# Output projection and cross query: 128-column operand of high and low parts, sample row on VectorE, low weights on GpSimd

## The chip, the cores and the metric

The kernel runs on the eight cores of one Trainium2 chip, the same program on each: core c computes 64 rows of the prompt and one sample row of its own, and the cores exchange nothing. The time is that of the slowest core, in microseconds (us). The five engines of a core are TensorE (PE in the profile, its weight loads PEld), VectorE (DVE), ScalarE (ACT), GpSimd (POOL) and SyncE (SP, which issues the loads of the weights here). Each runs its own queue in order, and they meet through semaphores.

## The reference, cut to what matters

One decoder layer, all of it in f32. The input projection and the two mixers (RWKV-7 and differential attention) come first; their output `y` is 2048 wide. What follows is what this document is about:

```python
x = x + y @ lp['w_o']                                   # output projection
h = _rmsnorm(x, lp['norm_cross_g'])
q = (h @ w_cq).reshape(b, t, 4, 512) * 512 ** -0.5      # cross query
s = jnp.einsum('bthe,bmhe->bhtm', q, mk)                # mk = memn @ w_ck, 256 memory tokens
p = jax.nn.softmax(s, axis=-1)
x = x + jnp.einsum('bhtm,bmhe->bthe', p, mv).reshape(b, t, 2048) @ w_co   # mv = memn @ w_cv
hf = _rmsnorm(x, lp['norm_ffn_g'])
x = x + (silu(hf @ w_gate) * (hf @ w_up)) @ w_down      # 5632 hidden columns
return _rmsnorm(x, final_norm_g)
```

The sample row attends to cached keys and values of its own instead of `mk` and `mv`. `mk` and `mv` are outputs too.

## The kernel before, in words

Weights come in blocks of 128 x 2048 f32 (1 MB). After the input projection and the scan there are 212 of them, in an order that a function writes out, `post_blocks`: 16 blocks each of w_ck (`mk`), w_o (`wo`), w_cv (`mv`) and w_cq (`cq`), mixed with one another, then 16 of w_co, 88 of w_gate and w_up, 44 of w_down. We call the first 64 of them the projection stage.

Precision is kept by splitting. ScalarE copies a block into the rounded type f32r (`W.hi`, its output is called post_high), VectorE subtracts that from the block (`W.lo`, post_low, written over the raw block), and TensorE multiplies high by high, high by low and low by high. The activations are split in the same way (act_hi, act_lo). For a `wo` or `cq` block k, the function `rows` takes the 65 rows (64 of the prompt and the sample's) of activation tile k as the stationary operand and streams the four 512-column quarters of the weights past it, three times: 12 matmuls, which add into PSUM banks 0 to 3. An `mk` block is 48 matmuls of 256 columns, an `mv` block 24 of 512 columns.

What sets the order. SP loads block i when the block that had its place before is used up; six places serve the start of the stage and a seventh is added at block 12. There are four high tiles, so ScalarE makes the high part of block i when block i-4 is used. VectorE works in a loop over i: it first takes what block i produced out of PSUM (`memory_key`, `memory_values`, the residual sum `add_to_x`), and then makes the low part of block i+3. GpSimd has nothing to do in this stage. After `wo` 15 the sums go to x (line 1596); TensorE turns x (`transposed`, behind `mv` 4), VectorE multiplies by the gain and ScalarE and VectorE split the result (`split`), which is the operand of the `cq` blocks. After the last `cq` block VectorE scales q with the root of the mean square, TensorE turns it, and the scores (line 1881) follow. SP issues the load of block 67 when the scores are done (`KEYS_FROM`), since it lies on the place of the keys.

## Time and profile before

| | |
|---|---|
| median of 3 runs | 1560.51 us (1550.96 to 1575.89) |
| the profiled execution | 1553.28 us, span of its slowest core (1) 1551.5 us |
| spans of the eight cores | 1539.5 to 1551.5 us, granted clock 0.965 to 0.974 |
| busy on core 1 | PE 93%, PEld 72%, DVE 61%, ACT 47%, POOL 7% |
| loaded and stored by DMA | 312.97 MB, 202 GB/s over the span |
| the projection stage | 777.6 to 1057.4 us |

The profile is one execution, on the slowest core. A busy share is a mean over stages with different limits, so each stage is read by itself. A matmul's length in the timeline is longer than its distance to the next, since they overlap: four matmuls that are listed with 1.08 us start 0.23 us after one another. The chain of waits that the profile follows back from the end names the load of the weights (15% of the span) and TensorE's lines (30%).

### The profile page before, as it was taken

How to read it: one execution, taken by the hardware profiler on the slowest of the kernel's cores; microseconds unless marked ns; L12 is line 12 of the kernel's file. 1: busy time of each engine (PE TensorE's matmuls, PEld its weight loads, DVE VectorE, ACT ScalarE, POOL GpSimd, SP SyncE). 2: the span in 40 equal slices, each digit the busy share in tenths (PEclk: the TensorE clock that was granted, in tenths of full speed). 3: DMA queues.
4: the chain of work that ended last, by engine and by line, in shares of the span. 5: the costliest groups of instructions: out<-in, count | busy, mean ns of one | idle time of the engine just before them, and what ended most of it. 6: DMA issues, size and time to landing. Idle time of an engine off the chain costs nothing.

```text
span 1551.5 us, 26880 instructions; the slowest of 8 cores (1539.5 to 1551.5 us)
## 1 busy us (share of the span) xinstructions
PE 1439.8 (93%) x11928; PEld 1113.7 (72%) x11928; DVE 946.5 (61%) x1031; ACT 723.4 (47%) x695; POOL 104.6 (7%) x110
## 2 busy tenths in 40 slices
PE   5899999999999859999899999998989999999997
PEld 4799999999998538888798887764545555555553
DVE  5533332354544556777675555564878878787776
ACT  5432222222211455555454444354667666666665
POOL 0100000000000622334100000000000000000000
PEclk9899999899999769999999999999989999999999
DMA  8144212533331960000178686688999999999994
GB/s 271 61 157 159 71 71 82 122 124 123 113 125 49 285 200 13 3 3 4 59 255 278 243 293 220 215 283 300 323 336 340 339 343 341 343 335 344 334 345 163
DMA packets 52971, 312.97 MB, mean 202 GB/s; under 512 B 7268, under 2 KB 11508, under 8 KB 18678
## 3 DMA queue, kind: packets, MB, share of 16 engines
q1 hardware_dynamic: 48216, 294.47, 55.8%
q0 software_dynamic: 4640, 16.79, 3.4%
q8 instruction: 94, 1.54, 0.4%
q14 instruction: 21, 0.17, 0.0%
HBM read 305.42 MB, written 5.81 MB: 201 GB/s over the span
## 4 chain that ended last, share of the span: by engine, by line
PE 30%; DMA 15%; DVE 3%; ACT 2%; issue 1%; DVEq 0%; ACTq 0%
DMA post_raw<-w 15%; PE ps L1750 9%; PE ps L1940 6%; PE ps L1813 6%; PE ps L1828 6%; DVE post_low L231 2%; ACT post_high L227 1%; PE ps L1881 1%; PE ps L1898 0%; PE ps L1773 0%; DVE q_tokens L1700 0%; DVE x_tokens L1596 0%; PE ps L1849 0%; PE ps L1783 0%; DVE gate_sigmoid L1726 0%
## 5 line engine op out<-in xcount | busy, mean ns | idle before, releaser
L231 DVE TENSOR_TENSOR post_low<-post_raw,post_high 128x2048 fp32r<-128x2048 f32 x212 | 482.2, 2289 | 117.5 <-ACT post_high L227 116.7
L227 ACT ACTIVATE post_high<-post_raw 128x2048 fp32r<-128x2048 f32 x212 | 404.4, 1916 | 262.4 <-DMA post_raw<-w 140.4
L231 DVE TENSOR_TENSOR in_low<-in_raw,in_high 128x2048 fp32r<-128x2048 f32 x50 | 114.5, 2292 | 202.3 <-ACT in_high L227 202.3
L644 PE MATMUL ps<-h_hi,in_high 128*128 128x256 f32 (+2 forms) x1072 | 220.3, 286 | 17.0 <-DVE h_lo L519 15.5
L644 PE MATMUL ps<-h_hi,in_low 128*128 128x256 f32 (+2 forms) x1072 | 220.9, 286 | 0.0
L644 PE MATMUL ps<-h_lo,in_high 128*128 128x256 f32 (+2 forms) x1072 | 219.1, 285 | 0.0
L227 ACT ACTIVATE in_high<-in_raw 128x2048 fp32r<-128x2048 f32 x50 | 95.7, 1915 | 262.9 <-DMA in_raw<-w 262.9
L644 PEld LDWEIGHTS ps<-h_hi,in_high 128*128 128x128 f32 x1072 | 170.7, 193 | 19.6 <-DVE in_low L231 17.4
L644 PEld LDWEIGHTS ps<-h_hi,in_low 128*128 128x128 f32 x1072 | 168.2, 192 | 6.5 <-issue 6.5
L644 PEld LDWEIGHTS ps<-h_lo,in_high 128*128 128x128 f32 x1072 | 168.2, 192 | 0.0
L1940 PE MATMUL ps<-post_high,act_hi 128*65 128x512 f32 x352 | 98.9, 403 | 12.2 <-DVE post_low L231 9.4
L1940 PE MATMUL ps<-post_high,act_lo 128*65 128x512 f32 x352 | 97.3, 399 | 0.0
L1940 PE MATMUL ps<-post_low,act_hi 128*65 128x512 f32 x352 | 97.1, 398 | 0.0
L1184 PE MATMUL ps<-inverse 64*64 64x64 f32 x2560 | 92.6, 222 | 4.5 <-ACT inverse L994 2.2
L1184 PEld LDWEIGHTS ps<-inverse 64*64 64x64 f32 x2560 | 82.4, 136 | 13.9 <-ACT inverse L994 6.2
L1940 PEld LDWEIGHTS ps<-post_high,act_hi 128*65 128x65 f32 x352 | 44.3, 137 | 55.6 <-DVE post_low L231 22.8
L1813 PE MATMUL ps<-mem_hi,post_high 128*128 128x256 f32 x256 | 73.3, 286 | 0.0
L1940 PEld LDWEIGHTS ps<-post_low,act_hi 128*65 128x65 f32 x352 | 48.4, 137 | 34.6 <-issue 1.6
L1940 PEld LDWEIGHTS ps<-post_high,act_lo 128*65 128x65 f32 x352 | 48.2, 137 | 34.4 <-issue 1.2
L1813 PE MATMUL ps<-mem_lo,post_high 128*128 128x256 f32 x256 | 72.7, 284 | 0.0
L1813 PE MATMUL ps<-mem_hi,post_low 128*128 128x256 f32 x256 | 72.5, 283 | 0.0
L1750 PE MATMUL ps<-post_high,hidden_hi 128*65 128x512 f32 x176 | 49.1, 401 | 6.8 <-DVE post_low L231 6.4
(319 smaller groups left out, 1958.2 us busy)
## 6 DMA issues: line engine op xcount, KB each, us to landing
post_raw<-w SPq DMA_DIRECT2D x212, 1024.0 KB, 24.4
in_raw<-w SPq DMA_DIRECT2D x50, 1024.0 KB, 5.6
k_v_lora<-xt SPq DMA_DIRECT2D x4, 1028.0 KB, 15.2
mem<-memt SPq DMA_DIRECT2D x1, 2048.0 KB, 8.9
mk_o<-mem_keys SPq DMA_DIRECT2D x1, 2048.0 KB
cached_mem_keys<-mkc SPq DMA_DIRECT2D x1, 2048.0 KB, 15.3
cached_mem_values<-mvc SPq DMA_DIRECT2D x1, 2048.0 KB, 21.2
mv_o<-mem_values SPq DMA_DIRECT2D x1, 2048.0 KB
```

Source lines behind the costliest of these rows:

```text
L227: act.activation(self.hi_of(i), self.raw_of(i), ACT.Copy).then_inc(self.hi_done, 1)
L231: dve.tensor_tensor(self.lo_of(i), self.raw_of(i), self.hi_of(i).bitcast(f32), ALU.subtract).then_inc(self.lo_done, 1)
L644: mm = pe.matmul(ps[:, 2 * (turn[i] % 2) + s, 0:m], wt[:, k * 128:k * 128 + 128], at[:, k, a:a + m], start=(n == 0), stop=(n == len(steps) ...
L1184: mm = pe.matmul(ps[rows, 4 * q + b, n * CH:n * CH + CH], sl[rows, left, j, :], sl[rows, right, j, :], start=True, stop=True)
L1750: mm = pe.matmul(ps[T, banks[n], :], at[:, k, 0:NTOK], wt[:, n * 512:n * 512 + 512], start=(first and y == 0), stop=(last_ and y == 2))
L1813: mm = pe.matmul(ps[:, mem_bank("mk", n), 0:MEM], wt[:, k * 128:k * 128 + 128], mem[:, k, :], start=(k == 0 and y == 0), stop=(k == KT - 1 ...
L1828: mm = pe.matmul(ps[:, mem_bank("mv", n // 4) + m, :], mem[:, 4 * (n % 4) + k, m * 128:m * 128 + 128], wt[:, k * 512:k * 512 + 512], start ...
L1881: mm = pe.matmul(ps[cols, h // 2, h % 2 * MEM:h % 2 * MEM + MEM], qT[:, 4 * h + e, cols], keys[:, 4 * h + e, :], start=(e == 0), stop=(e = ...
L1940: mm = pe.matmul(ps[T, 2 * (n % 2) + c // 4, :], at[:, c % 4 * 4 + k, 0:NTOK], wt[:, k * 512:k * 512 + 512], start=(c % 4 == 0 and y == 0 ...
```

## The change

Four things are altered, all in the projection stage.

1. For `wo` and `cq` the high and low parts of the 64 prompt rows lie side by side in one tile, act_hi_lo. A new function `stacked` multiplies all 128 columns by the high weights (four matmuls, which give the high rows and the low rows in 128 partitions) and the 64 high columns by the low weights (four matmuls into the first 64 partitions): 8 matmuls for 12. The two halves are added afterwards.
2. The sample's row leaves TensorE: `sample_step` lets VectorE multiply the raw block with the sample's column and add it to a running sum, two instructions of 128 x 1024 a block. TensorE then sums over the partitions: four products with a column of ones for x (`sample_row`), sixteen of one column each for q.
3. The low part of these 32 blocks is made by GpSimd (`lo_by_pool`), after VectorE has read the raw block.
4. `post_blocks` writes another order: after five `mk` come five times `wo`, `wo`, `mk`, then six times `wo`, `mk`; then four `mv`; then twelve times `cq`, `mv`; then four `cq`.

What hangs on these: the residual sum for x is 12 additions instead of 4 (`first_sum`), the turning of x stands behind `mv` 0 and the split at `mv` 1, and q is copied from PSUM unscaled, two quarters by VectorE and two by ScalarE, and turned and halved by plain f32 products with a double identity (32 products for 16 transposes). The root is given to the softmax instead (`pos`, `opp`).

```diff
@@ post_blocks
     b = [("mk", n) for n in range(5)]
-    b += [y for n in range(11) for y in (("wo", n), ("mk", 5 + n))]
-    b += [y for n in range(5) for y in (("wo", 11 + n), ("mv", n))] + [("mv", n) for n in range(5, 8)]
-    b += [y for n in range(3) for y in (("cq", n), *(("mv", m) for m in range(8 + 3 * n, min(11 + 3 * n, KT))))]
-    return b + [("cq", n) for n in range(3, KT)]
+    b += [y for n in range(5) for y in (("wo", 2 * n), ("wo", 2 * n + 1), ("mk", 5 + n))]
+    b += [y for n in range(10, KT) for y in (("wo", n), ("mk", n))] + [("mv", n) for n in range(4)]
+    b += [y for n in range(12) for y in (("cq", n), ("mv", 4 + n))]
+    return b + [("cq", n) for n in range(12, KT)]
@@ Weights
+    def lo_by_pool(self, pool, i):
+        pool.wait_ge(self.hi_done, i + 1)
+        pool.wait_ge(self.raw_read, 2 * self.order(i) + 2)
+        pool.tensor_tensor(self.lo_of(i), self.raw_of(i), self.hi_of(i).bitcast(f32), ALU.subtract).then_inc(self.lo_done_pool, 1)
...
+            @block.gpsimd
+            def _(pool):
+                for i in W.pooled:
+                    W.lo_by_pool(pool, i)
@@ VectorE
+                def sample_step(i):
+                    kind, n = seq[i]
+                    s = W.order(i)
+                    dve.wait_ge(W.landed[W.slot[i]], 16 * W.uses[i])
+                    for y in range(2):
+                        src = W.raw_of(i)[:, 1024 * y:1024 * y + 1024]
+                        if n == 0:
...
+                            ins = dve.tensor_scalar(s_sum[y][:, :], src, s_col[:, 0, :], None, ALU.mult)
+                        else:
+                            dve.wait_ge(W.raw_read, 2 * s - 1 + y)
+                            ins = dve.scalar_tensor_tensor(s_sum[y][:, :], src, s_col[:, n, :], s_sum[y][:, :], ALU.mult, ALU.add)
+                        ins.then_inc(W.raw_read, 1)
...
+                def first_sum():
+                    dve.wait_ge(x_in, 16)
+                    dve.wait_ge(PF.sem, PF.at("xs"))
+                    row = slice(CH, CH + 1)
+                    for b in B4:
+                        cs = slice(512 * b, 512 * b + 512)
+                        step(dve.tensor_tensor(x[row, cs], ps[32 * b:32 * b + 1, 6, :], x[row, cs], ALU.add), f"x1s_{b}")
+                    for y, rows in (("x1h_", AA), ("x1_", BB)):
+                        for b in B4:
...
+                            step(dve.tensor_tensor(x[AA, cs], ps[rows, OUT[1][b], :], x[AA, cs], ALU.add), f"{y}{b}")
@@ VectorE, the loop
-                    if seq[i] == ("wo", KT - 1):
-                        dve.wait_ge(x_in, 16)
-                        add_to_x(1, i + 1)
-                    if seq[i] == ("mv", 4):
-                        split(1, "g_cross", lambda b: 6 + b % 2)
-                        mean_square(1)
+                    if seq[i] == ("wo", KT - 1):
+                        first_sum()
                     if i + 3 < CO:
-                        W.lo(dve, i + 3)
+                        prepare_block(i + 3)
...
-                for b in B4:
-                    step(dve.tensor_scalar(q_tok[T, 512 * b:512 * b + 512], ps[T, b, :], rs(1), XD ** -0.5, ALU.mult, ALU.mult), f"q{b}")
+                for b in (0, 2):
+                    step(dve.tensor_copy(q_tok[:, 512 * b:512 * b + 512], ps[:, b, :]), f"q{b}")
@@ TensorE
+                def stacked(i, k):
+                    pe.wait_ge(W.hi_done, i + 1)
+                    def high():
+                        for n in range(4):
+                            mm = pe.matmul(ps[:, n, :], act2[:, k, :], W.hi_of(i)[:, n * 512:n * 512 + 512],
+                                           start=(k == 0), stop=(k == KT - 1))
+                        return mm
+                    def low():
+                        W.need_lo(pe, i)
+                        for n in range(4):
+                            mm = pe.matmul(ps[AA, n, :], act2[:, k, 0:CH], W.lo_of(i)[:, n * 512:n * 512 + 512], start=False, stop=False,
+                                           skip_group_check=True)
+                        return mm
+                    for part in (low, high) if k == KT - 1 else (high, low):
+                        mm = part()
+                    mm.then_inc(W.used, 1)
...
-                need(VM, "v3")
-                transposed(lambda k: q_tok[T, k * 128:k * 128 + 128], lambda b: need(VF, f"q{b}"), "qt")
+                for b in B4:
+                    need(AF if b % 2 else VF, f"q{b}")
...
+                    for e in range(4):
+                        k = 4 * b + e
+                        pe.matmul(ps[:, QT_BANK[b], e * OWN:e * OWN + CH], q_tok[:, k * 128:k * 128 + 128], C("ident2"), start=True, stop=True)
+                        mm = pe.matmul(ps[:, QT_BANK[b], e * OWN + CH:e * OWN + NTOK], s_sum[k // 8][:, k % 8 * 128:k % 8 * 128 + 128],
+                                       C("ones")[:, 0:1], start=True, stop=True)
```

How the queues move. On VectorE, in the stretch where `wo` and `mk` alternate, before (post_low is the low part of a block, the numbers are places of blocks):

```order
L231 TENSOR_TENSOR post_low_9199<-post_raw_9198,post_high_9216 128x2048
L1584 TENSOR_TENSOR mem_keys<-ps,rstd_mem 128x256
L231 TENSOR_TENSOR post_low_9201<-post_raw_9200,post_high_9217 128x2048
L231 TENSOR_TENSOR post_low_9203<-post_raw_9202,post_high_9218 128x2048
L1584 TENSOR_TENSOR mem_keys<-ps,rstd_mem 128x256
```

and with the change, one round of `wo`, `wo`, `mk`:

```order
L1646 SCALAR_TENSOR_TENSOR sample_sum_9240<-post_raw_9198,sample_col,sample_sum_9240 128x1024
L1646 SCALAR_TENSOR_TENSOR sample_sum_9241<-post_raw_9198,sample_col,sample_sum_9241 128x1024
L1646 SCALAR_TENSOR_TENSOR sample_sum_9240<-post_raw_9200,sample_col,sample_sum_9240 128x1024
L1646 SCALAR_TENSOR_TENSOR sample_sum_9241<-post_raw_9200,sample_col,sample_sum_9241 128x1024
L1619 TENSOR_TENSOR mem_keys<-ps,rstd_mem 128x256
L234 TENSOR_TENSOR post_low_9203<-post_raw_9202,post_high_9218 128x2048
```

Each low part of a `wo` block has become two halves of a sample sum, with two operands in SBUF (the raw block and the running sum). The low parts themselves stand on GpSimd's queue, one behind the other, with their two waits:

```order
L243 TENSOR_TENSOR post_low_9205<-post_raw_9204,post_high_9217 128x2048 [waits post_raw_read,post_hi_done]
L243 TENSOR_TENSOR post_low_9195<-post_raw_9194,post_high_9218 128x2048 [waits post_raw_read,post_hi_done]
L243 TENSOR_TENSOR post_low_9199<-post_raw_9198,post_high_9216 128x2048 [waits post_raw_read,post_hi_done]
L243 TENSOR_TENSOR post_low_9201<-post_raw_9200,post_high_9217 128x2048 [waits post_raw_read,post_hi_done]
L243 TENSOR_TENSOR post_low_9205<-post_raw_9204,post_high_9219 128x2048 [waits post_raw_read,post_hi_done]
```

There are 32 such rows, and none before them in this stage. On TensorE two neighbouring blocks of w_o now read

```order
L1838 MATMUL ps<-post_high_9217,act_hi_lo 128x512 x4
L1845 MATMUL ps<-post_low_9205,act_hi_lo 64x512 x4
L1838 MATMUL ps<-post_high_9218,act_hi_lo 128x512 x4
L1845 MATMUL ps<-post_low_9195,act_hi_lo 64x512 x4
```

where before one block was

```order
L1750 MATMUL ps<-post_high_9217,act_hi 65x512 x4
L1750 MATMUL ps<-post_high_9217,act_lo 65x512 x4
L1750 MATMUL ps<-post_low_9205,act_hi 65x512 x4
```

so a block is 8 matmuls for 12, and the second four wait for GpSimd.

## Rows read from the trace of the kernel before

**Rows 1.** Busy time by stretch: engines with instruction counts, granted clock, DMA share, GB/s.
```profile
813.00:909.00 96.00, 96.00 (x675) 83.17 (x674) 54.85 (x35) 43.96 (x23) 0.00 (x0) 1.00 0.73 256
...
1136.00:1405.00 269.00, 257.54 (x1090) 143.96 (x1091) 218.62 (x127) 180.09 (x116) 0.00 (x0) 0.98 1.00 340
```

**Rows 2.** Timeline of PE, first matmuls of blocks: start us, length us, instruction.
```profile
813.43 1.08 PE L1750 MATMUL ps<-post_high,act_hi 128*65 128x512 f32 x4
...
816.20 0.28 PE L1813 MATMUL ps<-mem_hi,post_high 128*128 128x256 f32 x1
...
821.94 1.09 PE L1750 MATMUL ps<-post_high,act_hi 128*65 128x512 f32 x4
...
943.23 0.62 PE L1828 MATMUL ps<-post_high,mem_hi 128*128 128x512 f32 x2
...
951.37 0.71 PE L1828 MATMUL ps<-post_high,mem_hi 128*128 128x512 f32 x2
...
962.65 0.63 PE L1828 MATMUL ps<-post_high,mem_hi 128*128 128x512 f32 x2
...
968.27 1.07 PE L1750 MATMUL ps<-post_high,act_hi 128*65 128x512 f32 x4
```

**Rows 3.** Groups of DVE by shape, from 777 us on: busy, mean ns, idle before.
```profile
L231 DVE TENSOR_TENSOR post_low<-post_raw,post_high 128x2048 fp32r<-128x2048 f32 x212 | 482.2, 2289 | 117.5 <-ACT post_high L227 116.7
...
L1741 DVE SCALAR_TENSOR_TENSOR x_tokens<-x_tokens,token_cols,g_final 65x1024 f32<-65x1024 f32 x1 | 1.3, 1280 | 0.0
L1697 DVE TENSOR_TENSOR act_lo<-y_mixed,act_hi 128x1056 fp32r<-128x1056 f32 x1 | 1.3, 1252 | 0.0
```

**Rows 4.** Timeline of POOL, squares of the keys, while DVE adds others.
```profile
35.06 1.11 POOL L349 TENSOR_TENSOR keys_values<-keys_values 128x514 f32<-128x514 f32 x1 [33.04 <-ACT keys_values L413]
36.62 1.30 POOL L349 TENSOR_TENSOR keys_values<-keys_values 128x514 f32<-128x514 f32 x1 [0.45 <-ACT keys_values L413]
```

**Rows 5.** DVE at line 349: one instruction, then all nine (min/median/max ns).
```profile
36.83 1.64 DVE L349 TENSOR_TENSOR keys_values<-keys_values 128x514 f32<-128x514 f32 x1
...
L349 DVE TENSOR_TENSOR keys_values<-keys_values x9: 694/1402/1644, 35.1 to 44.8; 128x514 f32<-128x514 f32 x9
```

**Rows 6.** DVE at line 1123, two SBUF operands (min/median/max ns).
```profile
L1123 DVE TENSOR_TENSOR inverse<-inverse,cn x16: 424/426/833, 595.5 to 755.0; 128x256 f32<-128x256 f32 x16
```

**Rows 7.** Groups of POOL by shape over the whole span.
```profile
L955 POOL TENSOR_TENSOR state_v<-rhs,state_v 64x512 f32<-64x512 f32 x14 | 19.2, 1374 | 97.7 <-ACT rhs L994 97.2
...
L976 POOL TENSOR_TENSOR mem_sq_sum<-mem_sq_sum,mem_sq 128x256 f32<-128x256 f32 x15 | 10.9, 726 | 1.2
L973 POOL TENSOR_TENSOR mem_sq<-mem 128x256 f32<-128x256 f32 x15 | 9.2, 617 | 1.2
...
L2029 POOL MEMSET const-uint8-127<- 128x1 uint8 x1 | 0.1, 119 | 0.0
```

**Rows 8.** Timeline of DVE: low part of wo 0; first residual sum and split.
```profile
805.57 2.29 DVE L231 TENSOR_TENSOR post_low<-post_raw,post_high 128x2048 fp32r<-128x2048 f32 x1 [0.30 <-ACT post_high L227]
...
944.21 2.47 DVE L1596 TENSOR_TENSOR x_tokens<-ps,x_tokens 65x512 f32<-65x512 f32 x4
...
949.23 0.43 DVE L1603 TENSOR_TENSOR act_gained<-ps,vt 128x260 f32<-128x260 f32 x1 [0.35 <-PE ps L1763]
...
957.69 0.16 DVE L1615 RECIPROCAL token_cols<-token_cols 65x1 f32<-65x1 f32 x1 [1.53 <-ACT token_cols L1469]
```

**Rows 9.** Timeline of PE: eight plain f32 products, later the end of the projections.
```profile
768.48 2.49 PE L1849 MATMUL ps<-sample_state,step_keys 128*128 128x64 f32 x16 [0.83 <-DVE step_keys L1619]
...
1056.50 1.08 PE L1750 MATMUL ps<-post_low,act_hi 128*65 128x512 f32 x4
...
1061.03 0.64 PE L1881 MATMUL ps<-mem_keys,cross_q_T 128*32 128x256 f32 x2
```

**Rows 10.** Longest wait of the DMA queue SP, 1057 to 1100 us; then its next issue.
```profile
SPq L221 <- PE ps L1881: 22.4, 1, 22.4
...
1069.29 0.80 SPq L221 DMA_DIRECT2D post_raw<-w  x2
```

More of the change, by code:

```diff
@@ L182, with __init__ @@
 class Weights:
[L185 removed]
+    def __init__(self, nc, sem, name, w, first, n, room, slots, highs, high_room=None, width=BLK, joins=(), pooled=()):
         self.w, self.first, self.n, self.highs = w, first, n, highs
+        self.pooled = pooled
         order = list(range(slots - len(joins)))
@@ L231, in lo, with order, need_lo @@
         dve.tensor_tensor(self.lo_of(i), self.raw_of(i), self.hi_of(i).bitcast(f32), ALU.subtract).then_inc(self.lo_done, 1)
+    def order(self, i):
+        return sum(m in self.pooled for m in range(i))
+    def lo_by_pool(self, pool, i):
+        pool.wait_ge(self.hi_done, i + 1)
+        pool.wait_ge(self.raw_read, 2 * self.order(i) + 2)
+        pool.tensor_tensor(self.lo_of(i), self.raw_of(i), self.hi_of(i).bitcast(f32), ALU.subtract).then_inc(self.lo_done_pool, 1)
+    def need_lo(self, pe, i):
+        if i in self.pooled:
+            pe.wait_ge(self.lo_done_pool, self.order(i) + 1)
+        else:
+            pe.wait_ge(self.lo_done, i + 1 - self.order(i))
 def flat(a):
@@ L1352, in decoder_kernel @@
         scol = room("token_cols", [128, 4, 8])
+        s_col = room("sample_col", [128, KT, 1])
         assert room.at <= lora_at
+        s_sum = [nc.alloc_sbuf_tensor_at(f"sample_sum{s}", [128, 1024], f32, offset=at_) for s, at_ in enumerate((mem_small, tmp_at))]
         g2_in = sem("gate_up_in")
@@ L1458, in split_hi @@
                     act.wait_ge(VF.sem, VF.at(f"g{n}_{b}"))
-                    act.activation(four(ah, b), four(tmp, b), ACT.Copy).then_inc(AF.next(f"h{n}_{b}"), 1)
+                    to, src = (act2[:, 4 * b:4 * b + 4, 0:CH], tmp[:, 4 * b:4 * b + 4, 0:CH]) if n == 1 else (four(ah, b), four(tmp, b))
+                    act.activation(to, src, ACT.Copy).then_inc(AF.next(f"h{n}_{b}"), 1)
                 def root_set(n):
@@ L1502, in _ @@
                         W.hi(act, i + 3)
+                act.wait_ge(W.used, CO)
+                for b in (1, 3):
+                    act.activation(q_tok[:, 512 * b:512 * b + 512], ps[:, b, :], ACT.Copy).then_inc(AF.next(f"q{b}"), 1)
                 act.wait_ge(state_out, 48)
@@ L1505, in _ @@
                     act.wait_ge(PF.sem, PF.at(f"qt{b}"))
-                    act.activation(four(qT, b), quad(4 + b), ACT.Copy).then_inc(AF.next(f"qt{b}"), 1)
+                    act.activation(four(qT, b), quad(QT_BANK[b]), ACT.Copy).then_inc(AF.next(f"qt{b}"), 1)
                 W.hi(act, CO)
@@ L1604, in split @@
                         dve.wait_ge(AF.sem, AF.at(f"h{n}_{b}"))
-                        step(dve.tensor_tensor(four(al, b), four(tmp, b), four(ah, b).bitcast(f32), ALU.subtract), f"l{n}_{b}")
+                        to, src, high = (four(al, b), four(tmp, b), four(ah, b))
+                        if n == 1:
+                            to, src, high = act2[:, 4 * b:4 * b + 4, CH:], tmp[:, 4 * b:4 * b + 4, 0:CH], act2[:, 4 * b:4 * b + 4, 0:CH]
+                        step(dve.tensor_tensor(to, src, high.bitcast(f32), ALU.subtract), f"l{n}_{b}")
                 def mean_square(n):
@@ L1752, in rows, with sample_row @@
                     mm.then_inc(W.used, 1)
+                def stacked(i, k):
[6 more added lines that the diff above has]
+                    def low():
+                        W.need_lo(pe, i)
+                        for n in range(4):
[5 more added lines that the diff above has]
+                    mm.then_inc(W.used, 1)
+                def sample_row():
+                    pe.wait_ge(W.raw_read, 2 * KT)
+                    for n in range(4):
+                        mm = pe.matmul(ps[32 * n:32 * n + 1, 6, :], C("ones")[:, 0:1], s_sum[n // 2][:, n % 2 * 512:n % 2 * 512 + 512],
+                                       start=True, stop=True, tile_position=(0, 32 * n))
+                    mm.then_inc(PF.next("xs"), 1)
                 def square(i0, banks, ready):
@@ L1836, in turn_first @@
                     if b < 2:
-                        need(VM, "v0")
+                        need(VM, f"k{KT - 1}")
                     else:
```

71 lines of the change are left out of this document (50 added, 21 removed).

## The prediction

> **What bounds the kernel now.** I read the stretches first, then the timeline of each engine in the stage that changes. In the stretch table TensorE is busy all of the time while the four projections are mixed, at the full clock; DVE works 55 of 96 us, POOL not at all, and the DMA engines are at 0.73 [rows 1]. So the stage is bound by TensorE. Its block distances are regular: `wo` 816.20 - 813.43 = 2.77 us (12 matmuls), `mk` 821.94 - 816.20 = 5.74, `mv` 968.27 - 962.65 = 5.62 (24 matmuls); `mv` 4, with the turning of x behind it, takes 951.37 - 943.23 = 8.14 [rows 2]. The last low matmuls start at 1056.50, so the stage ends at E = 1057.4, and the first scores start at 1061.03 [rows 9]. From 1136 on the DMA engines are busy all the time at 340 GB/s [rows 1]: there the loads are the bound. SP stands 22.4 us for the scores and issues its next load at 1069.29 [rows 10]; from that point the remaining bytes, which the change leaves alone, set the end. So whatever the change does to the moment when the scores are done reaches the end one to one, and a gain or loss elsewhere doesn't.
>
> **TensorE.** A block loses four of twelve matmuls. Four of 128 columns cost 4 x 5.62 / 24 = 0.94, four of 64 columns at most 4 x 2.77 / 12 = 0.92: 1.86 for 2.77 us, 0.91 less, and 32 x 0.91 = 29.1 us over the stage. Added: the four one-column products for x, plain f32 over 512 columns, at four different column strips. From below they run side by side, about 1 us; from above one after the other, 4 us; I take 1.5, and the ends are 3 us apart.
>
> **VectorE and GpSimd.** A `wo` or `cq` block costs VectorE two halves of 1024 columns, 1.25 us each by the nearest rows (1.25 for 1056 columns, 1.28 for a scalar-tensor-tensor of 1024), so 2.5, in place of a subtraction of 2.29 [rows 3]. That alone is nothing: DVE has 40% idle. GpSimd's subtraction of 128 x 2048 is not in the trace. A start costs it about 0.1 us (the one-column memset); 256 columns of two different operands take 0.73, 512 take 1.37 (64 partitions), 514 on 128 partitions 1.11 [rows 4, 7]. Scaled by columns the 1.11 gives 4.4 us, the 0.73 with its start taken off 5.1, and the straight line through 0.73 and 1.11 gives 3.4. I take 4.4: the 514-column row is the nearest in shape and the longest. The Trainium skill, "GPSIMD Engine Reference", section 3.1, measured 4.5 us for a two-input f32 add of 2048 columns; with it the sum below would be 3 us longer.
>
> Now the row that decides. At line 349 both engines add squares that lie in SBUF. DVE alone takes 0.694 us (the minimum), and 1.40 to 1.64 when POOL is adding [rows 5]. At 36.62 POOL begins and takes 1.30 to 37.92; DVE's instruction starts at 36.83 and ends at 38.47 [rows 4, 5]. Take its own 0.69 off the end: it got going at 37.78, 0.14 us before POOL was done. Line 1123, two operands in SBUF as well, takes 0.43 or, beside a POOL copy, up to 0.83 [rows 6]. So an instruction of DVE with two SBUF operands and one of POOL don't run side by side; the later one waits for nearly the whole of the earlier one. Both the sample's halves and every remaining `W.lo` are such instructions. The instructions that read PSUM (mem_keys, the sums) are not affected.
>
> So VectorE's two-operand work and GpSimd's work have to be added. A pooled block needs 2.5 + 4.4, less twice 0.14 for the overlap at a hand-over, plus twice 0.08 for a semaphore: 6.8 us. The chain is serial in any case, since GpSimd waits for both halves of its block. Against that stands TensorE's 2 x 1.86 + 5.74 = 9.5 us for `wo`, `wo`, `mk` (needs 2 x 6.8 + 2.29 = 15.9), 7.6 for `wo`, `mk` (needs 9.1) and 7.5 for `cq`, `mv` (needs 9.1). The pair of engines is the bound in all three.
>
> **The sum, in order of time.** The sample of `wo` 0 takes the place of the low part at 805.57 [rows 8]. From there 16 x 6.8 + 11 x 2.29 (`mk` 5 to 15) + 1.25 (the activations' low part) = 135.3, so the last low part of w_o is ready at 940.9, and TensorE has done its block at 941.8, and the sample's row at 943.3. VectorE then has 12 additions of 0.62 (2.47 / 4 [rows 8]): 950.7; a low part, the keys and two more low parts, 7.3: 958.0. Only then does the split begin, while TensorE was through with `mk` 15 and `mv` 0 at 943.3 + 5.7 + 5.6 = 954.6: the turning of x waits some 3 us more than now. The split chain took 957.85 - 949.23 = 8.6 [rows 8], with three small instructions more 9: 967. Then 16 x 6.8 + 12 x 2.29 = 136.3, and four high matmuls behind the last low ones: E = 1104, against 1057.4, +47.
>
> Behind E: the path from the last block to the scores is 1061.03 - 1057.4 = 3.6 now. Eight plain f32 products of 64 columns took 2.49 us, at a clock that was partly low [rows 9]; 32 of them, half with one column, cost 7 (at the faster half of that row's spacing) to 10. With 0.7 for the first copy that is 8 to 11 against 3.6, I take +5. Sum: +52, so 1553.3 + 52 = 1605. The profiled execution is 7 us under the median of the three runs, which also holds a run 22 us above it; I forecast **1605** from the profiled one, and let the range hold the rest.
>
> What I cost at nothing: GpSimd's queue is empty here [rows 1], so its waits hold up nobody else. SP's store of the keys now stands behind block 37 and waits for `mk` 15, which comes after the 12 additions: blocks loaded ahead cover it (six places of 6 to 9 us). The cached keys are loaded after `mv` 15, now four blocks before E instead of 13; with 6.8 us a block that is 27 us, enough; on a fast path it would be about 10, and the scores could wait for some of it. The two copies of q on ScalarE, at 0.6, lie beside VectorE's. The loads need 2 MB in 9 us or 3 MB in 16, less than the 340 GB/s that the DMA engines show.
>
> **Rivals.** (a) *Side by side.* Long instructions share the port after all, and POOL's 4.4 hides beside DVE. Then TensorE paces the stage: -29 + 1.5 + 3 (the later split) + 5 (q), and the last four `cq` blocks, 1.86 us each on TensorE, wait for POOL, whose high tiles are at most four ahead: +8. Together -12: 1541, no slower than before. For it: two `wo` need 2 x 4.4 of POOL in 9.5 of TensorE, a fit; the waits seen are behind instructions of about 1 us only. Against: nothing in rows 5 and 6 looks like sharing. It decides if DVE's subtraction stays below 2.6 us while POOL works. The matmuls now alternate between 128 and 64 output columns; if each change let the array run empty, the cost is at most a matmul's length less its distance to the next (1.08 us for four at a distance of 0.23 [rows 2]: 0.39 - 0.23 = 0.16), twice a block, 10 us, which would leave 1551. The Trainium skill, "TensorEngine Tiling (Array Packing)", Key Properties, has such a rule: a change of the tiling mode drains the engine. No run here shows it for these widths, and in my forecast it lies under the wait for GpSimd. (b) *Cheaper exclusion.* POOL follows the straight line, 3.4 us, or lets DVE in between: 32 x 1.0 = 32 less, 1573. (c) *Dearer.* POOL at 5.1, 32 x 0.7 = +22, or TensorE, which now stands 2 to 4 us at a time, falls to the low clock: 1627. That the change doesn't do what it says is no case: 8 matmuls for 12 stand in the queue.
>
> **Numbers.** Forecast 0.62 (own range 1580 to 1625), (a) 0.17, (b) 0.13, (c) 0.08. The range for 8 in 10 goes from (a) to just above (c): 1541 to 1630. Within 2% of 1553 (about what a measurement can tell from no change) is 1522 to 1584: all of (a) but 0.02, most of (b), a twentieth of the forecast; so 0.02 faster, 0.30 the same, 0.68 slower.
>
> **What would show it.** Right: DVE's subtractions of 2048 columns at up to 6 us beside a working POOL, TensorE idle before the low matmuls, released by GpSimd; about 15 to 16 us a round of three blocks, 9 a pair. Wrong: the subtraction at 2.3 beside a busy POOL, or POOL under 4 us.

## The result and the profile after

The changed kernel takes 1617.9 us (median of four runs), the kernel before 1555.7 in the same session: ratio 1.0407 (95% interval 1.0381 to 1.0433), so slower by 4%. The ratios here and below leave out runs in which some of the cores show a lower granted clock and a longer span, as one run of the changed kernel does (1657.3 us; the others 1611.8 to 1618.0). The forecast was 1605 in a range of 1541 to 1630: the time lies inside, 13 us above the point. The profiled execution took 1617.7 us (span 1615.9, core 1), against 1553.3 (1551.5): +64.4, where the sum had +52.

The same two stretches as in [rows 1], in the profile after (PE, PEld, DVE, ACT and POOL busy, granted clock, DMA share, GB/s):

```profile
813.00:909.00 96.00, 74.12 (x429) 62.94 (x428) 87.93 (x39) 35.31 (x19) 62.34 (x12) 0.88 0.61 221
1136.00:1405.00 269.00, 254.57 (x1114) 142.43 (x1109) 211.91 (x127) 177.20 (x120) 0.00 (x0) 0.98 1.00 338
```

In the first, TensorE has gone from 96.0 to 74.1 busy microseconds of 96 and the DMA engines from 0.73 to 0.61: neither is the bound any more. VectorE, with 55 before, shows 88, and GpSimd, with nothing, 62. Together they are 150 in a stretch of 96, which looks as if both worked well side by side. They did not, as the durations of single instructions show (minimum, median and maximum in ns, then first and last start):

```profile
L243 POOL TENSOR_TENSOR post_low<-post_raw,post_high x31: 4495/6481/6526, 813.5 to 1100.7; 128x2048 fp32r<-128x2048 f32 x31
L234 DVE TENSOR_TENSOR post_low<-post_raw,post_high x27: 2277/2280/6602, 813.6 to 1071.3; 128x2048 fp32r<-128x2048 f32 x27
L1646 DVE SCALAR_TENSOR_TENSOR sample_sum<-post_raw,sample_col,sample_sum x59: 1269/1274/5626, 812.0 to 1095.1; 128x1024 f32<-128x1024 f32 x59
```

Every group has a floor and a ceiling. GpSimd's low part takes 4.50 alone and 6.5 at most, VectorE's 2.28 and 6.60, a sample half 1.27 and 5.63. The additions are the other engine's instruction: 6.60 - 2.28 = 4.32, 5.63 - 1.27 = 4.36, nearly GpSimd's 4.50; 6.5 - 4.5 = 2.0, nearly VectorE's 2.28. A waiting instruction is recorded as busy. Three consecutive rows (timelines of DVE and POOL: start, length, instruction) show the order:

```profile
981.91 2.28 DVE L234 TENSOR_TENSOR post_low<-post_raw,post_high 128x2048 fp32r<-128x2048 f32 x1
984.11 5.59 DVE L1646 SCALAR_TENSOR_TENSOR sample_sum<-post_raw,sample_col,sample_sum 128x1024 f32<-128x1024 f32 x1
```
```profile
982.14 6.48 POOL L243 TENSOR_TENSOR post_low<-post_raw,post_high 128x2048 fp32r<-128x2048 f32 x1 [9.52 <-ACT post_high L230]
```

VectorE starts at 981.91 and is not disturbed. GpSimd is released at 982.14, ends at 988.62; less its own 4.50 it got going at 984.12, where VectorE's instruction ended (984.19). The sample half stands from 984.11, ends at 989.70; less its 1.27 it began at 988.43, 0.19 before GpSimd was done. First come, first served, and held for the whole instruction. The Trainium skill, "SBUF — State Buffer", Who interferes with whom, has a VectorE instruction with two SBUF inputs contend with a GpSimd instruction that reads SBUF, calls what they contend for an exclusive lock, and lets the issue order decide who waits; these rows agree.

What it does to the blocks is read from GpSimd's starts, first in the rounds `wo`, `wo`, `mk`, then in the pairs:

```profile
813.46 4.54 POOL L243 TENSOR_TENSOR post_low<-post_raw,post_high 128x2048 fp32r<-128x2048 f32 x1 [2.43 <-DVE sample_sum L1646]
822.69 5.49 POOL L243 TENSOR_TENSOR post_low<-post_raw,post_high 128x2048 fp32r<-128x2048 f32 x1 [4.69 <-DVE sample_sum L1646]
829.41 4.56 POOL L243 TENSOR_TENSOR post_low<-post_raw,post_high 128x2048 fp32r<-128x2048 f32 x1 [1.23 <-DVE sample_sum L1646]
...
895.48 6.51 POOL L243 TENSOR_TENSOR post_low<-post_raw,post_high 128x2048 fp32r<-128x2048 f32 x1 [2.42 <-DVE sample_sum L1646]
904.42 6.51 POOL L243 TENSOR_TENSOR post_low<-post_raw,post_high 128x2048 fp32r<-128x2048 f32 x1 [2.43 <-DVE sample_sum L1646]
```

A round is 829.41 - 813.46 = 15.95 us (forecast 15.9; before 2 x 2.77 + 5.74 = 11.3 [rows 2]), a pair 8.94 (forecast 9.1). TensorE's waits from 813 to 1110 us (waited for: us in total, times, longest):

```profile
PE ps L1845 <- POOL post_low L243: 47.1, 25, 4.6
PE ps L1869 <- DVE act_gained L1675: 4.4, 2, 3.5
PE ps L1919 <- DVE post_low L234: 4.3, 5, 1.0
```

The low matmuls (L1845) wait for GpSimd. The end of the stage, which answers to [rows 9]:

```profile
1105.38 1.94 PE L1845 MATMUL ps<-post_low,act_hi_lo 128*64 128x512 f32 x4 [3.85 <-POOL post_low L243]
1107.11 1.91 PE L1838 MATMUL ps<-post_high,act_hi_lo 128*128 128x512 f32 x4
1109.81 0.43 PE L1988 MATMUL ps<-cn,q_tokens 128*128 128x64 f32 x2 [0.79 <-DVE q_tokens L1778]
1120.84 0.64 PE L1997 MATMUL ps<-mem_keys,cross_q_T 128*32 128x256 f32 x2
```

The last block ends at 1107.11 + 1.91 = 1109.02, and the scores start 11.8 us later. The table splits each kernel's profiled span in this way, from the same lines of its timeline: E is the end of the last cross-query block, then the path to the first score, the scores, and the rest. A line for each experiment is given here for comparison.

| profiled execution, slowest core | E | path | scores | rest | span |
|---|---|---|---|---|---|
| before | 1057.6 | 3.4 | 8.2 | 482.3 | 1551.5 |
| after | 1109.0 | 11.8 | 9.9 | 485.2 | 1615.9 |
| low parts on VectorE | 1054.4 | 14.5 | 9.0 | 485.8 | 1563.7 |
| no sample sum | 1050.1 | 12.6 | 9.0 | 484.7 | 1556.4 |
| before, with idle GpSimd work | 1085.6 | 3.2 | 7.1 | 482.4 | 1578.3 |
| half of the sum in PSUM | 1103.0 | 14.5 | 9.1 | 481.7 | 1608.4 |

So +64.4 = 51.4 (E) + 8.4 (path) + 1.7 (scores) + 2.9 (rest). Each line is one core, and the eight cores of a run differ: E is 1048.5 to 1057.6 over the cores of the kernel before and 1097.4 to 1110.5 over those of the changed one, the path 3.2 to 3.5 and 11.5 to 14.5, the scores 7.1 to 9.8 and 8.4 to 9.9, the rest 478.6 to 484.0 and 477.5 to 485.2. Only the first two terms stand clear of that spread.

### The profile page after: what moved, and what is told of

The parts are those of the page before. It is cut to its first block, busy times and chain, and to the rows that moved or that the text cites. A ratio compares the mean times of both kernels' runs of the same rounds, so it can differ in the third digit from the quotient of the medians.

```text
span 1615.9 us, 26876 instructions; the slowest of 8 cores (1598.6 to 1615.9 us)
## 1 busy us (share of the span) xinstructions
PE 1444.2 (89%) x11856; PEld 1121.1 (69%) x11856; DVE 1059.4 (66%) x1073; ACT 724.9 (45%) x697; POOL 288.5 (18%) x142
## 4 chain that ended last, share of the span: by engine, by line
PE 17%; DVE 15%; DMA 13%; ACT 2%; issue 2%; POOL 2%; POOLq 0%; DVEq 0%; ACTq 0%
DMA post_raw<-w 13%; PE ps L2056 7%; DVE sample_sum L1646 7%; DVE post_low L234 5%; PE ps L1828 4%; POOL post_low L243 2%; PE ps L1934 2%; ACT post_high L230 2%; PE ps L1919 1%; PE ps L1997 1%; PE ps L2014 1%; PE ps L1845 1%; PE ps L1988 0%; DVE x_tokens L1668 0%; DVE x_tokens L1631 0%
## 5 line engine op out<-in xcount | busy, mean ns | idle before, releaser
L234 DVE TENSOR_TENSOR post_low<-post_raw,post_high 128x2048 fp32r<-128x2048 f32 x180 | 436.4, 2434 | 88.6 <-ACT post_high L230 87.8
L243 POOL TENSOR_TENSOR post_low<-post_raw,post_high 128x2048 fp32r<-128x2048 f32 x32 | 185.4, 5794 | 169.1 <-DVE sample_sum L1643 85.2
L1646 DVE SCALAR_TENSOR_TENSOR sample_sum<-post_raw,sample_col,sample_sum 128x1024 f32<-128x1024 f32 x60 | 153.7, 2608 | 0.0
L724 POOL DMA_INDIRECT page_ring<-kc,page_rows x16 | 16.2, 1015 | 464.3 <-SPq L710 455.2
L1845 PE MATMUL ps<-post_low,act_hi_lo 128*64 128x512 f32 x128 | 39.0, 429 | 49.3 <-POOL post_low L243 47.1
L1919 PE MATMUL ps<-mem_hi,post_high 128*128 128x256 f32 x256 | 78.3, 306 | 4.3 <-DVE post_low L234 4.3
L1919 PE MATMUL ps<-mem_lo,post_high 128*128 128x256 f32 x256 | 76.7, 300 | 0.0
```

The costliest lines, as they stand in the source:

```text
L234: dve.tensor_tensor(self.lo_of(i), self.raw_of(i), self.hi_of(i).bitcast(f32), ALU.subtract).then_inc(self.lo_done, 1)
L243: pool.tensor_tensor(self.lo_of(i), self.raw_of(i), self.hi_of(i).bitcast(f32), ALU.subtract).then_inc(self.lo_done_pool, 1)
L724: pool.indirect_dma_start(out=ring[:, n % SLOTS, :], out_offset=None, in_=rows, in_offset=bass.IndirectOffsetOnAxis(ap=ids[:, n % PAGES:n ...
L1646: ins = dve.scalar_tensor_tensor(s_sum[y][:, :], src, s_col[:, n, :], s_sum[y][:, :], ALU.mult, ALU.add)
L1845: mm = pe.matmul(ps[AA, n, :], act2[:, k, 0:CH], W.lo_of(i)[:, n * 512:n * 512 + 512], start=False, stop=False, skip_group_check=True)
L1919: mm = pe.matmul(ps[:, mem_bank("mk", n), 0:MEM], wt[:, k * 128:k * 128 + 128], mem[:, k, :], start=(k == 0 and y == 0), stop=(k == KT - 1 ...
```

## Experiments

Theory T: GpSimd's instructions and VectorE's instructions with two SBUF operands exclude each other, so their times add, and this sum paces the stage. Rival B: GpSimd is slow by itself (its mean is 5.8 us), without exclusion. Rival C: the cost lies in the block order, the later split, or the alternation of 128 and 64 output columns.

### Low parts back on VectorE

```
     if i in W.pooled:
         sample_step(i)
+        W.lo_by_pool(dve, i)     # the same subtraction, issued by VectorE
-@block.gpsimd: for i in W.pooled: W.lo_by_pool(pool, i)
```

> The low parts of w_o and w_cq go back to VectorE, behind the two halves of the sample's sum; GpSimd does nothing. Stacked blocks, block order, sample's sum and the path to the scores stay. Theory T (GpSimd's subtraction and VectorE's two-operand instructions exclude each other, so their times add): a round wo, wo, mk costs VectorE 2 x (2.5 + 2.29) + 2.29 + 0.43 = 12.3 us in place of 16.0, a pair 7.5 in place of 8.95, the four blocks at the end 4.8 in place of 6.8. 5 x 3.7 + 18 x 1.4 + 4 x 2 = 52 us less: the last low matmuls end near 1055 to 1060 in place of 1109, the time is 1555 to 1568, about the kernel before. Rival C (the cost is the new block order, the later split and the 128 and 64 column matmuls in turn, not GpSimd): still 1600 or more. If TensorE is not cold at the end, the path from the last block to the scores also falls from 12 to about 9 us.

Measured: 1565.7 us, ratio to the kernel before 1.0072 (1.0051 to 1.0094); E 1054.4. The sample's halves, 1.27 to 5.63 in the changed kernel:

```profile
L1641 DVE SCALAR_TENSOR_TENSOR sample_sum<-post_raw,sample_col,sample_sum x58: 1273/1277/1281, 816.9 to 1046.9; 128x1024 f32<-128x1024 f32 x58
```

None of these halves waits any more, nor does a low part (2.30 us at most), though VectorE does more work than before. 52 of the 62 us between the two kernels are gone with GpSimd's instructions, while order, split, shapes and the query's path stayed: C falls as the main cause. The second part of the expectation missed: the path did not shrink to 9 but grew to 14.5 (below). Together with 3.5 us in the rest, that is why E is 3 us earlier than before and the time still 0.7% longer.

### No sample sum

```
     kind, n = seq[i]
+    if n:
+        return
...
-pool.wait_ge(self.raw_read, 2 * self.order(i) + 2)
+pool.wait_ge(self.raw_read, 2 + 2 * (self.order(i) >= KT))
```

> GpSimd keeps the low parts, but the sample's sums are left out from the second block of each matrix on (the sample's row is then wrong). Theory T: a round costs the shared port 2 x 4.5 + 2.29 = 11.3 to 11.6 us, a pair 6.8, below TensorE's 7.6, and the last four blocks 4.5 each. 5 x 4.5 + 6 x 1.35 + 12 x 1.4 + 4 x 2.3 = 56 us less: the last block ends near 1050 to 1056, the time is 1555 to 1565; GpSimd's subtraction takes 4.5 us, or up to 6.8 when it begins behind VectorE's 2.29. Rival B (GpSimd is by itself as slow as its mean of 5.8 us, no exclusion): every subtraction stays at 5.8, VectorE's at 2.3. Rival C (order, split, matmul shapes): 1600 or more.

Measured: 1558.8 us, ratio 1.0017 (0.9993 to 1.0042); E 1050.1. Left out are the sample's sums from the second block of each matrix on, so the sample's row is wrong, and with them GpSimd's wait for these halves. GpSimd's low parts, and TensorE's wait for them from 813 to 1050 us:

```profile
L243 POOL TENSOR_TENSOR post_low<-post_raw,post_high x32: 4555/4876/6682, 809.4 to 1042.0; 128x2048 fp32r<-128x2048 f32 x32
```
```profile
PE ps L1842 <- POOL post_low L243: 5.2, 4, 2.9
```

With the same GpSimd instructions for the same blocks the loss is gone, and TensorE waits 5.2 us for them in place of 47.1, so they alone do not pace the stage. Their floor is 4.56 and not 5.8; up to 6.7 stands only where VectorE's 2.29 lies ahead. B falls as well. That GpSimd had to wait for the halves of its own block falls away with the same edit; the next experiment has neither the halves nor that wait.

### The kernel before, with GpSimd work that nobody needs

```
+@block.gpsimd: 28 x  pool.wait_ge(W.hi_done, i + 1)      # i: the wo blocks, cq 0 to 11
+    16 x tensor_tensor(q_tok, mh, ml, subtract)          # 128 x 2048, result not read
+    12 x tensor_tensor(q_tok, q_tok, q_tok, subtract)
```

> The kernel before, with 28 GpSimd subtractions of 128 x 2048 added beside the w_o and w_cq blocks, whose result nobody reads and for which no engine waits in the stage. Theory T: VectorE's low parts take 2.29 us plus what is left of a GpSimd instruction, up to 6.8; a pair of blocks then costs 4.5 + 2 x 2.29 = 9.1 against TensorE's 8.5, and each of the last cq blocks 6.8 against 2.77 (9 of them: 36 us); the time rises by 35 to 50 us, to 1590 to 1605. Rival B (no exclusion, GpSimd is only slow): VectorE's low parts stay at 2.29 and the time stays within 5 us of the kernel before.

Measured: 1581.4 us, ratio 1.0178 (1.0156 to 1.0200), +26 in place of 35 to 50. VectorE's low parts from 811 us on, and the added GpSimd instructions:

```profile
L231 DVE TENSOR_TENSOR post_low<-post_raw,post_high x58: 2274/2291/6712, 810.9 to 1077.9; 128x2048 fp32r<-128x2048 f32 x58
```
```profile
L1461 POOL TENSOR_TENSOR q_tokens<-mem_hi,mem_lo x16: 4822/5580/6740, 802.9 to 939.8; 128x2048 f32<-128x2048 f32 x16
L1464 POOL TENSOR_TENSOR q_tokens<-q_tokens x12: 3600/5462/5707, 970.7 to 1063.8; 128x2048 f32<-128x2048 f32 x12
```

Instructions with no result that anyone uses lengthen the kernel before by 26 us, and VectorE's 2.29 becomes 6.71: the exclusion needs no part of the change. (The edit also lets ScalarE and VectorE wait for this work before they write into q_tokens; the profile shows no wait of either for GpSimd, and the path is 3.2 us.) The size missed, in part, for a reason that the last row shows: the subtraction of a tile from itself takes 3.60, not 4.5, so one of the last `cq` blocks costs 3.60 + 2.28 less the hand-overs, 5.6 us by the starts, rather than 6.8. And the added work was through at 1069 us: by TensorE's starts, only five blocks, from 1043.5 to 1071.6, came at that pace, where nine were expected.

### Half of the sum in PSUM

```
+acc = ps[:, 6:8, :] if (kind, y) == ("wo", 0) else s_sum[y]
-scalar_tensor_tensor(s_sum[y], src, s_col, s_sum[y], mult, add)
+scalar_tensor_tensor(acc, src, s_col, acc, mult, add)
```

> The first half of the sample's sum of w_o is accumulated in PSUM (two free banks) in place of SBUF, so that this instruction reads one operand in SBUF and one in PSUM; one copy to SBUF at the end. Theory T: this half runs beside GpSimd, at most 1.5 us in each place instead of waiting 4 us for it, and its 1.25 us leaves the shared sum: a round falls from 16.0 to between 13.5 and 15, a pair in the w_o stage from 8.95 to about 8; the last block ends 8 to 18 us sooner, the time is 1600 to 1610. w_cq's halves, both in SBUF, still take up to 5.6. Rival (any VectorE instruction waits for GpSimd, wherever its operands lie): 1618 unchanged, and the PSUM half takes up to 5.6 as well.

Measured: 1610.4 us, ratio 1.0365 (1.0343 to 1.0387); E 6 us earlier than in the changed kernel on the slowest core, 2 less than the expectation's lower end, and the path 2.7 longer there. Over the eight cores the median of E is 10 us earlier (1095.5 against 1105.8), and seven of the eight paths are 11.6 to 11.9. The two kinds of halves, and three rows from the timelines of POOL and DVE at the second `wo` block:

```profile
L1649 DVE SCALAR_TENSOR_TENSOR sample_sum<-post_raw,sample_col,sample_sum x45: 1270/1277/5631, 811.5 to 1089.1; 128x1024 f32<-128x1024 f32 x45
L1649 DVE SCALAR_TENSOR_TENSOR ps<-post_raw,sample_col,ps x15: 1275/1278/1282, 810.3 to 923.7; 128x1024 f32<-128x1024 f32 x15
```
```profile
809.05 5.46 POOL L243 TENSOR_TENSOR post_low<-post_raw,post_high 128x2048 fp32r<-128x2048 f32 x1 [56.39 <-DVE sample_sum L1646]
```
```profile
810.28 1.28 DVE L1649 SCALAR_TENSOR_TENSOR ps<-post_raw,sample_col,ps 128x1024 f32<-128x1024 f32 x1
811.47 4.12 DVE L1649 SCALAR_TENSOR_TENSOR sample_sum<-post_raw,sample_col,sample_sum 128x1024 f32<-128x1024 f32 x1
```

One line of code, the same length, the same engine: with both tiles in SBUF up to 5.63 us, with the accumulator in PSUM never over 1.28, though ten of the fifteen overlap with GpSimd's work. In the rows GpSimd ends at 814.51, so its own 4.50 began at 810.01; the PSUM half runs inside that time and takes its 1.28, while the SBUF half behind it ends at 815.59, which less its 1.27 is 814.32. The PSUM half also writes to PSUM; but VectorE's keys, which read PSUM and write SBUF, take 0.41 to 0.43 in the whole changed kernel, beside GpSimd too. So it is the second SBUF operand that makes VectorE wait. The same section of the Trainium skill's "SBUF — State Buffer" says that a VectorE instruction with at most one SBUF input, outside the two-port modes, does not contend; the second row agrees.

### GpSimd's low part in four pieces

The four experiments from here ran on two further chips. On the first the kernel before takes 1609.3 us, and its runs allow no ratio; nothing of them is used. On the second the kernel before takes 1580.7 us, at a granted clock of 0.925 on cores 0 to 3 and 0.914 on cores 4 to 7 (means over its runs and the whole span), where the chip of the experiments above shows 0.971 on both. Only ratios of the second chip are compared, and the changed kernel itself was not run there.

```
-pool.tensor_tensor(lo, raw, hi, subtract).then_inc(...)
+for s in range(0, BLK, 512):
+    ins = pool.tensor_tensor(lo[s:s+512], raw[s:s+512], hi[s:s+512], subtract)
+ins.then_inc(...)
```

> The changed kernel with each low part of GpSimd as four instructions of 512 columns; the last one reports. Theory T (one instruction of either engine at a time, first come first served, held for the whole instruction): VectorE now gets in between the pieces, so its subtraction beside GpSimd takes 2.3 + 1.1 to 1.3 = at most 3.6 us in place of 6.6 and a sample's half at most 2.5 in place of 5.6; but the sum of the work is the same, so a round stays at 15.5 to 16.5 us and the time at 1610 to 1625. Rival (the waits come from something that GpSimd holds over a whole low part, or are a fixed cost of it): VectorE's waits stay at 4.3 us.

> GpSimd's low part in four instructions, once more on another chip. Theory T (exclusion for a whole instruction, first come first served): VectorE's subtraction beside GpSimd at most 3.6 to 4 us in place of 6.6, a sample's half at most 2.5, the sum of the work the same or a little dearer: 1610 to 1625. Rival (a fixed cost of a low part on GpSimd, or the whole low part held): VectorE's waits stay at 4.3 us.

Measured: ratio 1.0468 (1.0412 to 1.0524), where 1610 to 1625 would be 1.035 to 1.045: a little above, with the interval reaching into it.

```profile
L245 POOL TENSOR_TENSOR post_low<-post_raw,post_high x128: 1257/1295/3345, 805.9 to 1127.2; 128x512 fp32r<-128x512 f32 x128
```
```profile
L234 DVE TENSOR_TENSOR post_low<-post_raw,post_high x27: 2276/2507/3346, 814.1 to 1097.3; 128x2048 fp32r<-128x2048 f32 x27
```

VectorE now waits for one piece at most (3.35 - 2.28 = 1.07; a sample's half takes 2.32 at most): the lock is per instruction. Nothing is won, since the sum is what counts, and four pieces of 1.26 are 5.0 in place of 4.5 us. VectorE's waits fell from 4.3 to 1.1 us an instruction, and the loss stayed.

### What TensorE alone would make of it

The first two experiments together: low parts on VectorE, and no sample sum.

> Stacked blocks with the low parts on VectorE and without the sample's sums from the second block of each matrix on (the sample's row is then wrong): what TensorE alone would make of the stage. Theory T: TensorE's 29 us are there once nothing else is in the way: 1057.4 - 29 + 1.5 (row) + 3 (later split) = 1033 for the end of the last block, 12 to 14.5 us to the scores against 3.5; time 1538 to 1545. Rival C (128 and 64 column matmuls in turn cost TensorE some 10 us, or the order does): 1548 or more.

> Stacked blocks, low parts on VectorE, no sample sum beyond the first block of each matrix (the sample's row is then wrong), once more on another chip. Theory T: TensorE's 29 us are there; the last block ends at 1031 to 1036, the scores start 12 to 14.5 us later, time 1536 to 1545. Rival C (128 and 64 column matmuls in turn cost some 10 us, or the order does): 1548 or more.

Measured: ratio 0.9946 (0.9926 to 0.9966), where 1536 to 1545 would be 0.988 to 0.994; E is 1050.2, where 1031 to 1036 was expected, and the path 10.1. The sample's row is wrong as in the second experiment. TensorE is busy for the whole stretch now, at a clock of 0.85 (PE, PEld, DVE, ACT, POOL, clock, DMA, GB/s):

```profile
813.00:909.00 96.00, 96.00 (x617) 85.38 (x615) 61.19 (x37) 50.26 (x27) 0.00 (x0) 0.85 0.83 291
```

So a gain is there for a kernel whose sample came for nothing, about 8.5 us of it in the time. Over the whole span the granted clock is 0.913 on cores 0 to 3 and 0.902 on cores 4 to 7, for 0.925 and 0.914 in the kernel before; what the kernel before has in this stretch on this chip no trace shows, so how much of the 29 us the clock took and how much the longer path stays open.

### The query without the sample's products

```
-pe.matmul(..., q_tok[k], ident2);  pe.matmul(..., s_sum[k], ones[:, 0:1])
+pe.matmul(..., q_tok[k], with_zero)      # 65 columns, the last one zero
```

> The low parts on VectorE as in the first experiment, and behind the last block the sample's 16 one-column products are left out (the sample's query is then zero); the 16 others get a 65th column. Theory T (these products cost 0.39 us each at the low clock, and the path from the last block to the scores reaches the end one to one): the path falls from 14.5 to 8 to 8.5 us and the time from 1565 to 1558 to 1561. Rival (the scores would then wait for something else, as the cached keys): the path stays above 12 us.

> Low parts on VectorE and the sample's 16 one-column products left out (the sample's query is then zero), once more on another chip. Theory T: the path from the last block to the scores falls from 14.5 to 7.5 to 8.5 us, and the time from 1566 to 1558 to 1561. Rival (another wait takes their place): above 12 us, 1565.

Measured: ratio 1.0013 (0.9991 to 1.0036) against 1.0072 for the same kernel with these products on the first chip: about 9 us less, give or take 5 by the two intervals, where 5 to 8 were expected. The sample's query is zero here. The path is 7.8 us (1077.75 to 1085.55):

```profile
1075.84 1.91 PE L1834 MATMUL ps<-post_high,act_hi_lo 128*128 128x512 f32 x4
1078.53 7.09 PE L1985 MATMUL ps<-cn,q_tokens 128*128 128x65 f32 x32 [0.79 <-DVE q_tokens L1774]
1085.55 0.64 PE L1992 MATMUL ps<-mem_keys,cross_q_T 128*32 128x256 f32 x2
```

The path is these products and nothing hidden behind them; no other wait takes their place. It loses 14.5 - 7.8 = 6.7 us, and the 9 us of the time fit that within their uncertainty, though taken across two chips. So sixteen products with one column cost nearly as much as the sixteen with 65 (7.09).

### Only the output projection stacked

```
 seq as before; cq as before (12 matmuls, 65 rows)
+if seq[i + 3][0] == "wo": sample_step(n, i + 3)     # VectorE, then W.lo on VectorE
+wo: stacked(i, n)                                   # 8 matmuls; no GpSimd
+x turned behind mv 5 in place of mv 4
```

> The kernel before with w_o alone stacked: eight matmuls, the sample's sum and the low parts both on VectorE, nothing on GpSimd, block order of before, x turned one block later; w_cq and the query as before. VectorE then has 2.5 + 2 x 2.29 + 0.43 = 7.5 us for a pair wo, mk against TensorE's 7.6, so TensorE paces: 16 x 0.91 = 14.6 less, 1.5 for the row, 0 to 3 for the 12 additions; the last block ends at 1044 to 1047 in place of 1057, and the time is 1540 to 1547, ratio 0.990 to 0.995. If VectorE's small gaps push the pair above 8 us, half of that is gone: 1548 to 1552.

> The kernel with w_o alone stacked once more, on another chip (in its first run all cores of the chip, those of the kernel before too, ran some 50 us longer). TensorE paces, the last block ends at 1043 to 1047 in place of 1057, the time is 1540 to 1547, ratio 0.988 to 0.995. If VectorE paces after all, 1548 to 1552.

Measured: ratio 0.9973 (0.9952 to 0.9995). It is the one version that computes everything and is faster than before, by 0.3%, about a third of what was expected (0.5 to 1.2%). E is 1065.6, where 1043 to 1047 was expected, and the rest behind the scores is 496.9 on the slowest core (481.9 to 484.3 on cores 0 to 3, 489.9 to 496.9 on cores 4 to 7). TensorE is busy all of the time from 813 to 909 us here too, at a granted clock of 0.83 on its slowest core, against 1.00 in [rows 1], which is of another chip. Over the whole span the clock is 0.919 and 0.905 on the two halves of the cores, for 0.925 and 0.914 in the kernel before. Whether the clock ate the rest of the gain is open, for want of a profile of the kernel before on that chip.

## Why the prediction was right, and where it was not

**What bounds the stage.** Right: the shared work of VectorE and GpSimd, shown by taking away either half of it (the first two experiments) and by adding it to the kernel before. [rows 5], nine additions of 514 columns, carried it to instructions four times as long.

**Sizes.** TensorE's block was forecast at 1.86; in the pairs it is 979.85 - 978.00 = 1.85:

```profile
978.00 1.08 PE L1838 MATMUL ps<-post_high,act_hi_lo 128*128 128x512 f32 x4
978.91 1.10 PE L1845 MATMUL ps<-post_low,act_hi_lo 128*64 128x512 f32 x4
979.85 0.63 PE L1934 MATMUL ps<-post_high,mem_hi 128*128 128x512 f32 x2
```

GpSimd's 4.4 was 4.5, the half's 1.25 was 1.27, a round 15.95 for 15.9, a pair 8.94 for 9.1. The dearer case of rival (c), 5.1, falls; so does the straight line of (b). The 4.5 us of the Trainium skill, "GPSIMD Engine Reference", section 3.1, is what this trace shows.

**Rival (a)** falls with the exclusion. Its side question, whether a change between 128 and 64 columns costs anything, is answered by the rows above: the low group follows the high one after 0.91, the next block after 0.94, four spacings of 0.23 each. The Trainium skill, "TensorEngine Tiling (Array Packing)", Key Properties, has a drain at a change of the tiling mode; at these two widths no row shows time for one.

**The turning of x** came at the forecast times, the sums done at 950.5 (950.7), the split at 957.5 (958.0), TensorE's wait 3.5 (3), but partly by luck. The last low part of w_o was ready 3 us early, TensorE's low matmuls starting at 937.86 (940.9); block, sample's row and additions behind it then took 12.6 us in place of 9.8. In this last block the low matmuls stand first, so all eight wait for the low part, and TensorE had stood idle for 2.15 us before:

```profile
937.86 1.23 PE L1845 MATMUL ps<-post_low,act_hi_lo 128*64 128x512 f32 x4 [2.15 <-ACT post_high L230]
938.89 1.91 PE L1838 MATMUL ps<-post_high,act_hi_lo 128*128 128x512 f32 x4
```

That is 2.94 us, with the granted clock at 0.50 from 939 to 942, where the sum had 0.9. (The row names a copy of ScalarE as releaser; it is one for a later block, and ended at 937.72 like GpSimd's low part, 931.24 + 6.48, for which these matmuls wait.)

**First step that missed: the sum behind the split.** The sum let the pair of engines work without a gap from 967 on. The rows there:

```profile
969.43 5.34 DVE L234 TENSOR_TENSOR post_low<-post_raw,post_high 128x2048 fp32r<-128x2048 f32 x1 [1.56 <-ACT post_high L230]
978.20 1.41 DVE L1624 TENSOR_SCALAR mem_values<-ps,rstd_col 128x512 f32<-128x512 f32 x2 [3.42 <-PE ps L1934]
979.52 2.47 DVE L1646 SCALAR_TENSOR_TENSOR sample_sum<-post_raw,sample_col,sample_sum 128x1024 f32<-128x1024 f32 x2
```

VectorE is through with a low part at 974.77. Next in its queue stands the evacuation of `mv` 3, which TensorE, itself held up by the turning of x, has not done until 978.2; the sample's half for the next block stands behind it and begins at 979.52. The two engines' shared work rests for 4.75 us. From the first sample half of `cq` 0 (966.45; forecast 967) to the end of the last low part (1100.74 + 4.50 = 1105.24) it took 138.8 us for 136.3: without the gap it would have been 2.3 us less than forecast, as a pair takes 8.94 for 9.1. The prediction named what is queued behind a wait on other engines, but did not follow VectorE's queue here.

**Second step that missed: the block behind the last low part.** The sum had four high matmuls there, 0.94 us. It took 3.8, as here too all eight matmuls stand behind the low part (1105.38 to 1109.02, 3.64 us), at a granted clock of 0.50 and not 1.00. With this, E comes at 1109.0 in place of 1104.

**Third step that missed: the path behind E.** Forecast 8.6 (bounds 8 to 11), measured 11.8. The point was priced near the faster spacing of [rows 9], the upper bound at that row's mean. The granted clock in the changed kernel, 1090 to 1109, 1109 to 1113, 1113 to 1121 and 1121 to 1131 us (PE busy, clock, DMA share, GB/s):

```profile
1090.00:1109.00 19.00, 8.79 (x20) 0.56 0.93 330
1109.00:1113.00 4.00, 3.21 (x29) 0.93 0.00 0
1113.00:1121.00 8.00, 8.00 (x41) 0.50 0.01 2
1121.00:1131.00 10.00, 9.70 (x96) 0.73 0.00 0
```

TensorE stood waiting for GpSimd from 1088.08 to 1091.74, and in the block behind this wait the clock fell from 1.00, that is 2.4 GHz, to 0.50, 1.2 GHz; it came back with the first products and fell again at 1113, while they ran without a gap. From there on they take about twice as long, 0.86 us for a product of 64 columns and one of one column in place of 0.45; the scores, 8.2 before, take 9.9. Where the clock was at 0.50 from the first product on, with the low parts on VectorE and on cores 0 and 6 of the changed kernel itself, the path is 14.5, over the upper bound. The prediction gave the low clock a place in rival (c), as a property of the stage, and on this path only as far as the mixed clock of [rows 9] goes.

**One to one to the end.** The rest behind the scores is 482.3 before and 481.7 to 485.8 in the five other kernels of the table: right to within 3.5 us of 62, which is less than the cores of one run differ among themselves. In the changed kernel it cost 2.9 more, with 338 for 340 GB/s in the loads' stretch; which caused which was not tried. On the other chip the rest is not the same for all cores (see the last experiment), so there it is not shown.

**Covers.** The cached keys were there in time: TensorE shows no wait for them, and the last products end where the scores begin.

The profiled execution gained 64.4 us where the sum had 52, and the range was wide enough for these 12.4 = 4.4 (E) + 3.4 (path) + 1.7 (scores) + 2.9 (rest). Within E misses of both signs partly cancelled. Mechanism and size of the large term were right; what missed are a gap in one queue, four matmuls behind the last low part, and a clock.

## What to carry to other kernels

By these runs, work that moves from VectorE to GpSimd is only moved if VectorE's instructions beside it read at most one tile in SBUF; otherwise add up both engines' times for a round, as if they were one engine, and compare with the engine that bounds now. Where a trace shows the two side by side, look at minimum and maximum of one instruction: a ceiling that is the floor plus the other engine's instruction is a wait, though it counts as busy. An accumulator in a free PSUM bank took its instruction out of the sum.

## What the runs showed of the hardware

A subtraction of 128 x 2048 on GpSimd takes 4.50 to 4.56 us, with a tile subtracted from itself 3.60, in four pieces 4 x 1.26. A plain f32 product of 128 x 128 with one column costs TensorE nearly what one with 64 costs: by the starts in the changed kernel's path 0.19 us for 0.26 at the full clock, and 0.39 for 0.46 at half of it. And VectorE's product of 1024 columns with a column of scalars and no sum took 0.75 us, where the one with a sum took 1.27:

```profile
L1643 DVE TENSOR_SCALAR sample_sum<-post_raw,sample_col x4: 746/750/753, 804.0 to 967.1; 128x1024 f32<-128x1024 f32 x4
```
